# Decode of a hybrid trunk: value pages loaded through GpSimd's DMA queue, key pages through SyncE's

### What is the reference?

```python
k_past = cache_k[page_table].reshape((db, past_len) + cache_k.shape[2:])
v_past = cache_v[page_table].reshape((db, past_len) + cache_v.shape[2:])
...
def diff_mix(q, k_parts, v_parts, masks, lam):      # parts: past, new
    s = einsum('bqhcd,bkhcd->bhcqk', q, kp)         # per part, masked
    p = jax.nn.softmax(jnp.concatenate(scores, axis=-1), axis=-1)
    w = p[:, :, 0] - lam * p[:, :, 1]
    return sum of einsum('bhqk,bkhe->bqhe', w_part, vp) over the parts
```

### What was edited?

The value loads leave SyncE's program and become a part of GpSimd's, between its two subtractions. SyncE's loop now issues the eight key pages of sequence b and then the store of sequence b - 1; the splitting of a turn's keys into pages 4 to 7 and the next sequence's pages 0 to 3 is gone. On GpSimd each value load stands behind the wait for its buffer.

```diff
@@ block.sync
-                    for p in range(4):
-                        keys(1, p)
-                        values(0, p, False)
-                    with sp.Fori(1, DB - 1) as b:
-                        for p in range(4, PAGES):
+                    with sp.Fori(1, DB) as b:
+                        for p in range(PAGES):
                             keys(b, p)
-                        for p in range(4, PAGES):
-                            values(b - 1, p)
-                        for p in range(4):
-                            keys(b + 1, p)
-                        for p in range(4):
-                            values(b, p)
                         store(b - 1)
...
@@ block.gpsimd
-                    with pool.Fori(0, DB) as i:
-                        for p in (3, 7):
-                            pool.wait_ge(vh, PAGES * i + p + 1)
-                            nc.gpsimd.tensor_tensor(VL[p % 4], VB[:, p % 4, :], VH[p % 4].bitcast(F32), ALU.subtract)\
-                              .then_inc(vlp, 1)
+                    def load(i, p):
+                        src = cache_v[page(pool, i * PAGES + p), :, :, :]
+                        pool.dma_start(VB[:, p % 4, :], src.rearrange("a p h e -> (a p) (h e)"))\
+                            .then_inc(v_ld[p % 4], 16)
+
+                    def low(i, p):
+                        pool.wait_ge(vh, PAGES * i + p + 1)
+                        nc.gpsimd.tensor_tensor(VL[p % 4], VB[:, p % 4, :], VH[p % 4].bitcast(F32), ALU.subtract)\
+                          .then_inc(vlp, 1)
+
+                    def half(i, first, following):
+
+                        for s in range(3):
+                            if following is not None:
+                                pool.wait_ge(vl, 6 * i + 3 * (first // 4) + s + 1)
+                                load(following, (first + 4 + s) % PAGES)
+                        low(i, first + 3)
+                        if following is not None:
+                            pool.wait_ge(vlp, 2 * i + first // 4 + 1)
+                            load(following, (first + 7) % PAGES)
+
+                    pool.wait_ge(d_pt, 16)
+                    pool.wait_ge(pre, 1)
+                    for p in range(4):
+                        load(0, p)
+                    with pool.Fori(0, DB - 1) as i:
+                        half(i, 0, i)
+                        half(i, 4, i + 1)
+                    half(DB - 1, 0, DB - 1)
+                    half(DB - 1, 4, None)
```

More of the change, by code:

```diff
@@ L2014, in keys @@
                           .then_inc(k_ld[p % 4], 16)
[L2016 to L2026, removed]
                     def store(i):
@@ L2035, in _ @@
                         keys(0, p)
-                    for p in range(4):
-                        keys(1, p)
-                        values(0, p, False)
-                    with sp.Fori(1, DB - 1) as b:
-                        for p in range(4, PAGES):
-                            keys(b, p)
-                        for p in range(4, PAGES):
-                            values(b - 1, p)
-                        for p in range(4):
-                            keys(b + 1, p)
-                        for p in range(4):
-                            values(b, p)
-                        store(b - 1)
[L2049 to L2057, removed]
+                    with sp.Fori(1, DB) as b:
+                        for p in range(PAGES):
+                            keys(b, p)
+                        store(b - 1)
                     store(DB - 1)
```

### What does the profiler show before the change?

One profiled execution on the slowest core, in us unless ns is written; L12 is line 12 of the kernel. 1 busy time (PEld: TensorE's weight loads), 2 busy tenths in 40 slices (PEclk: granted clock), 3 DMA queues, 4 the chain that ended last, 5 costly groups with the idle time before them and its releaser, 6 DMA issues. The chain is left out here.

```text
span 2078.4 us, 40295 instructions
## 1 busy us (share of the span) xinstructions
PE 1826.7 (88%) x13011; PEld 1669.8 (80%) x13011; DVE 1153.2 (55%) x3279; ACT 806.3 (39%) x2208; POOL 379.9 (18%) x823
## 2 busy tenths in 40 slices
PE   5499999999999675998999999999999688888598
PEld 4399999999999564998889898898989666665398
DVE  4443544443443354246767667676677566666533
ACT  5333333333333223033534435344353356666401
POOL 1021221221221121011312213122131100101101
PEclk8699999999999776999999999999999888989699
DMA  4213113113211134222011120111200267777522
GB/s 118 64 32 65 31 33 65 34 30 65 34 30 15 39 88 131 78 103 87 26 50 32 31 63 12 51 32 31 63 12 11 82 228 257 257 243 241 157 73 84
DMA packets 157012, 165.21 MB, mean 79 GB/s; under 512 B 12314, under 2 KB 134266, under 8 KB 156914
## 3 DMA queue, kind: packets, MB, share of 16 engines
q1 hardware_dynamic: 152610, 159.85, 26.2%
q0 software_dynamic: 1184, 4.23, 0.8%
q10 hardware_dynamic: 3120, 0.01, 0.1%
HBM read 138.69 MB, written 25.37 MB: 79 GB/s over the span
## 5 line engine op out<-in xcount | busy, mean ns | idle before, releaser
L809 PE MATMUL PS<-WH,XH 128*128 128x384 f32 (+3 forms) x1152 | 369.4, 321 | 1.8 <-DVE WORK L731 1.8
L809 PE MATMUL PS<-WL,XH 128*128 128x384 f32 (+3 forms) x1152 | 356.9, 310 | 0.0
L809 PE MATMUL PS<-WH,XL 128*128 128x384 f32 (+3 forms) x1152 | 356.6, 310 | 0.0
L809 PEld LDWEIGHTS PS<-WH,XH 128*128 128x128 f32 (+1 forms) x1152 | 208.1, 181 | 6.6 <-DVE WORK L731 2.2
L809 PEld LDWEIGHTS PS<-WL,XH 128*128 128x128 f32 (+1 forms) x1152 | 208.2, 181 | 4.1
L809 PEld LDWEIGHTS PS<-WH,XL 128*128 128x128 f32 (+1 forms) x1152 | 207.8, 180 | 4.6
L1432 PE MATMUL PS<-WH,XH 128*128 128x256 f32 (+1 forms) x576 | 166.2, 289 | 34.4 <-DVE WL L1305 28.6
L1831 PE MATMUL PS<-WH,XH 128*128 128x256 f32 (+1 forms) x576 | 173.6, 301 | 2.3 <-ACT WORK L1586 2.1
L1831 PE MATMUL PD<-WH,XH 128*128 128x256 f32 (+1 forms) x576 | 169.4, 294 | 2.9 <-PEq L142 2.9
L1831 PE MATMUL PS<-WL,XH 128*128 128x256 f32 (+1 forms) x576 | 167.4, 291 | 0.0
L1831 PE MATMUL PS<-WH,XL 128*128 128x256 f32 (+1 forms) x576 | 167.0, 290 | 0.0
(11 more groups left out here) (335 smaller groups left out, 4411.3 us busy)
## 6 DMA issues: line engine op xcount, KB each, us to landing
RAW<-in_cache_k SPq DMA_DIRECT2D x64, 512.0 KB, 4.5
WORK<-in_cache_v SPq DMA_DIRECT2D x64, 512.0 KB, 4.4
RAW<-in_w_in_a SPq DMA_DIRECT2D x40, 512.0 KB, 6.3
RAW<-in_w_in_b SPq DMA_DIRECT2D x16, 512.0 KB, 6.3
RAW<-in_w_kv SPq DMA_DIRECT2D x16, 512.0 KB, 5.2
out<-WORK SPq DMA_DIRECT2D x16, 512.0 KB, 2.9
WORK<-in_x_prompt SPq DMA_DIRECT2D x8, 512.0 KB, 4.9
WORK<-d_G SPq DMA_DIRECT2D x8, 512.0 KB
```

The source lines that it names most:

```text
L809: last = nc.tensor.matmul(bank[0:rows, 0:n], x[:, k, tt], reg(w)[:, k, :], start=(i == 0), stop=(i == 3 * KT - 1))
```

### How long did it take before?

| | |
|---|---|
| median of 3 runs | 2082.85 us (2080.86 to 2088.14) |
| the profiled execution | span 2078.4 us |
| decode phase in it | about 1649 to 1947 us |
| 1760 to 1800 us of it, 40 us | PE busy 34.03, DVE 26.79, ACT 23.41, POOL 4.78; granted clock 0.91; DMA share 0.70, 243 GB/s |
| loads of key pages | 64 of 512 KB by SyncE, median 4.5 us from issue to landing |
| loads of value pages | 64 of 512 KB by SyncE, median 4.4 us |

### Faster or slower?

The edit cost 2.9% of the run time.

| | before | after |
|---|---|---|
| median | 2085.04 us (4 runs, 2080.86 to 2088.14) | 2143.76 us (4 runs, 2143.25 to 2147.56) |
| ratio to before | | 1.0286, interval 1.0269 to 1.0303 |
| span of the profiled execution | 2078.4 us | 2142.2 us |
| 40 us of decode (after: 1840 to 1880 us) | PE busy 34.03, granted clock 0.91, 243 GB/s | PE busy 28.52, clock 0.79, 204 GB/s |
| median from issue to landing, key page / value page | 4.5 / 4.4 us | 4.3 / 4.1 us |

The kernel is 58.7 us slower. The executions of the kernel before spread over 7 us.

A forecast was written before the change was run, and what follows sets the result against it. The prediction took decode to be bound by one ScalarE chain through copies, exponential and value output, with no transfer holding it up. It summed 2083 + 34 (keys behind the store) + 12 (GpSimd) + 1 (shared rings) = 2130 us, range 2110 to 2144.

The forecast's parts named there:

- that term: Decode, keys of sequences 2 to 7: issued behind the store, they make the exponential 5.7 us late, six times, 34 us.
- sharing at the start: Start of decode: the first sequence's keys share the rings with four value pages, 1 us.
- the GpSimd term: Value loads on GpSimd: slower issue and page 6's load before page 3's subtraction delay page 7, 1.5 us, eight times, 12 us.
- What the change was able to remove: ScalarE's short waits for value pages in decode, 0.2 to 0.8 us a turn, counted inside the other terms.
- The route named as the strongest one to a time that is not slower: Decode: late-wanted keys and early value issue remove both losses, giving 2079 us; chance within 0.3% 0.03, faster 0.02.

### Why was the prediction right in its direction and short in size?

The forecast was 2130 us, 47 us over the kernel before, within 2110 to 2144. Measured were 2143.76 us, at the very end of that range, and 58.7 us over the kernel before.

**The main cause of the outcome** is that SyncE's new order issues the next sequence's first key pages behind the store, which waits for the output of the turn before. TensorE and ScalarE then stand idle until a key page has been issued, landed and transposed, and the exponential comes 6.7 to 7.4 us later a turn, six turns, 41.9 of the 58.7 us. With only this order put back, and the values still on GpSimd's queue, the kernel took 2103.06 us instead of 2143.76. With this order, and all loads on SyncE (a semaphore increment stood ahead of each value load), it took 2127.94 us against 2084.18 for the kernel before. The direction and this mechanism were forecast.

**The step that failed is the size of that term.** The prediction held that page 0's keys leave 1.5 us after the store is issued, land 4.5 us later and need 1.09 us of copies, so that the exponential is 5.7 us late (5.8 by its own times), six times 34 us. In the turn from 1852.84 us on, all three parts came out otherwise:

- From the start of the store's issue to that of the key load the trace shows 2.16 us (1854.09 to 1856.25), not 1.5; over the six turns it was 2.1 to 2.6. The prediction took the 0.97 us between two loads of one turn for SyncE's register work; between the end of the store's issue and the next turn's load there are 1.66 us, and the trace of the kernel before already had 1.55 us there (1784.10 to 1785.65).
- From the load's issue to the first transpose of the page it shows 3.45 us (1856.25 to 1859.70; 3.2 to 3.7 over the six turns), not 4.5. Page 0 landed sooner than the median of all pages, which the prediction took; why was not sought. This error went the other way and hid part of the next one, so it is partly luck that the size came as close as it did.
- From the first transpose to the exponential it shows 2.62 us (1859.70 to 1862.32; 2.62 or 2.63 in all six turns), not 1.09. The prediction counted only ScalarE's copies and put TensorE's transposes, which stand between landing and copies, at nothing. The eight transposes of page 0 took 1.97 us, and ScalarE's first copy began 1.15 us after the first of them (1860.85).

The sum is 1.1 us in this turn. Over the six turns the term was 41.9 us where 34 were forecast, 7.9 of the 11.7 us by which the forecast change was short. The rest is 2.4 us more of sharing at the start, 1.4 us behind decode and 1.1 us that the two profiled executions do not show, less the 1.1 us by which the GpSimd term was too large.

**The granted clock is part of that step.** TensorE had stood idle for 6.97 us before page 0's transposes, and the granted clock in them was 0.50, the level of 1.2 GHz; before the change, with TensorE busy up to them, they took 1.09 us at 1.00 (1782.16 to 1783.25). In all six turns of the kernel after they took 1.96 or 1.97 us. From these rows we estimate that the low level costs up to 0.88 us a turn, 5.3 of the 41.9 us; no run here changed the clock alone. In the means over 40 us the clock fell from 0.84 to 0.91 before to 0.79 to 0.83 after. Outside this gap no cost of it shows: with the new order and all loads on SyncE the clock was 0.79 to 0.83 too, and the stretches from exponential to output copy took 30.5 us in the mean, against 30.6 before.

**GpSimd as the issuer, forecast 12 us.** The prediction said: page 6's load holds the subtraction of page 3 back by about 1 us, page 7's load leaves another 0.6 us later, and page 7 was wanted just then; 1.5 us, eight times. The traces show 1.1 us (page 3's copy ended at 1881.31 and the subtraction began 1.18 us later, at 1882.49; before, it began 0.08 us after the copy) and 0.6 us (from the subtraction's end to the end of the issue 1.85 us on GpSimd, 1.24 before on SyncE). The stretches from exponential to copy and the last turn grew by 1.58 + 8.43 + 0.88 = 10.9 us. The size was close, but by luck: an issue by GpSimd took 0.53 us here, not the 0.95 read from an earlier store, and what made up for it is the 1.19 to 1.29 us ahead of each such issue in which GpSimd waited for nothing that the profile shows, which the prediction did not count. In the kernel with the old key order and the values on GpSimd's queue, loading pages 2 and 6 by SyncE between key pages brought the excess of this stretch from 2.2 to 1.1 us a turn, and the subtraction again began 0.08 us after its copy. That run changed order and queue of these two pages together, so it supports GpSimd's order as a cause and does not part it from the queue. The rest was not taken apart by a run.

**Sharing the rings at the start, forecast 1 us.** It was 3.35 us to the first exponential: the four value pages went out at the same time as the first key pages, and key page 1 was late by some 3 us. In the kernel with the old key order and the values on GpSimd's queue the first exponential came 37.25 us after the start of decode; with the first value pages held back as well it came at 32.66 us (before 32.32). The Trainium skill, DMA: Bandwidth & Descriptors, section Issuing engines are not separate DMA queues, says that loads from all issuing engines run on the same 16 DMA engines and interleave. By that rule a second queue lends no bandwidth, and these two traces agree: key page 1's copy waited 4.15 us beside the value pages and 1.14 us without them.

**What the change was able to remove** was small, as forecast: ScalarE's waits for value pages came to 6.3 us in the whole decode before, and they rose to 17.9 us.

**The route named as the strongest one to a time that is not slower**, that key pages are wanted late enough, fell: TensorE's transposes waited 51.8 us for them, and 4.4 us before.

**Left open**: moving the values to GpSimd's queue cost 15.8 us with the new key order (2127.94 to 2143.76) and 18.9 us with the old one (2084.18 to 2103.06). Sharing at the start and GpSimd's order account for part of it; what the rest is, and where the 1.4 us behind decode come from, was not isolated.

### What carries over to other kernels?

In these runs a DMA issuer worked through its program in order, so a wait held back every load written behind it: the store's wait was worth 41 to 44 us, and a single value load that waits for its buffer, put ahead of four key loads and not between them, 25 us (2120.83 against 2096.09). When loads are split between two issuers, look for the waits of what is left on each one, above all a store that waits for results, and keep the next turn's first loads ahead of it; whose queue carried them was worth 16 to 19 us. GpSimd, which also computes, was a poor place for a load that is wanted just when it lands: its own work and the load delayed each other. And when a transfer is put on the critical path, count every step behind its landing, at the clock that the engine has after the wait.

### What did the runs show of the hardware?

- Issue by GpSimd: 528 ns in the median of 64 value loads; the same kind of instruction took 948 ns in eight stores of another phase of the kernel before. The loads are 512 KB, rows of 4 KB; the cause of the difference was not sought. SyncE's took 338 ns.
- From issue to landing the median was 4.1 us for GpSimd's loads and 4.3 for SyncE's in the kernel after. The Trainium skill, DMA: Bandwidth & Descriptors, section Specifications, gives a first-byte latency of about 1 us for GpSimd's path and 0.6 us for SyncE's. The trace shows no such lead for SyncE in whole pages of 512 KB; it times the landing of a whole page and not its first byte, and under different loads, so it does not contradict it either.
- The same 512 KB took very different times to land. The first key page behind the store was in use 3.2 to 3.7 us after its issue. The longest landing was 6.1 us for a value page before and 12.0 us after, and a page sent into a burst of four others was used 7.5 us after its issue.
- Eight transposes of 128x128 in f32 took 1.97 us at a granted clock of 0.50, after TensorE had stood idle for 6.97 us, and 1.09 us at 1.00, with TensorE busy up to them.
